# Instruction orders planned anew in a hybrid streaming encoder layer, with no GpSimd weight casts and shorter probability transposes for the first tiles

**Trace summary.** The page is one execution under the profiler, slowest core; times in us unless marked ns, Lnnn a source line. Parts: engine busy times, 40 slices in busy tenths (PEclk is TensorE's granted clock), DMA queues, the critical chain, the costliest instruction groups (busy, mean ns, idle before and its releaser), DMA issues.

```text
span 963.9 us, 33920 instructions; the slowest of 8 cores (948.8 to 963.9 us)
## 1 busy us (share of the span) xinstructions
PE 888.3 (92%) x12992; PEld 639.2 (66%) x12992; DVE 658.3 (68%) x1263; ACT 582.9 (60%) x1166; POOL 265.4 (28%) x444
## 2 busy tenths in 40 slices
PE   5796998899999999999999999999999999899974
PEld 3684654677776677776777777677777776667631
DVE  3567677567776677776677776777777777677733
ACT  5644456556665666666666666566666676666533
POOL 1115324302222322222322232122222222211623
PEclk8888999999999999999999999999999999999988
DMA  8999977567665676666676668677666677777952
GB/s 262 333 306 247 221 118 163 123 122 122 107 126 96 120 127 133 131 135 117 104 126 129 111 125 125 115 136 131 121 123 119 117 127 134 133 129 136 151 99 77
DMA packets 281392, 136.85 MB, mean 142 GB/s; under 512 B 259600, under 2 KB 268048, under 8 KB 278032
## 3 DMA queue, kind: packets, MB, share of 16 engines
q1 hardware_dynamic: 271872, 128.31, 66.3%
q0 software_dynamic: 9360, 6.36, 5.8%
HBM read 57.22 MB, written 19.94 MB: 80 GB/s over the span
## 4 chain that ended last, share of the span: by engine, by line
PE 62%; DMA 18%; SPq 6%; DVE 5%; ACT 5%; issue 4%; POOL 1%; DVEq 0%; ACTq 0%; POOLq 0%
PE bk L575 27%; DMA PT<-Pe 12%; PE bk L671 10%; PE bk L570 5%; PE bk L661 5%; PE bk L658 5%; DMA Wg<-wa 4%; SPq L1191 4%; PE scores L610 3%; PE pv L638 3%; PE bk L681 2%; ACT Pe L796 2%; PE scores L618 1%; ACT late L802 1%; DVE xr L1000 1%
## 5 line engine op out<-in xcount | busy, mean ns | idle before, releaser
L575 PE MATMUL bk<-xsT,Win 128*128 128x128 bf16 x6336 | 395.1, 223 | 14.7 <-POOL Win L1145 4.9
L575 PEld LDWEIGHTS bk<-xsT,Win 128*128 128x128 bf16 x6336 | 372.5, 100 | 26.5 <-issue 16.7
L796 ACT ACTIVATE Pe<-scores,nm 128x640 bf16<-128x640 f32 (+4 forms) x264 | 198.2, 754 | 114.5 <-DVE nm L968 107.2
L968 DVE TENSOR_REDUCE nm<-scores 128x1 f32<-128x640 f32 (+4 forms) x264 | 194.1, 775 | 26.7 <-PE scores L618 21.9
L671 PE MATMUL bk<-Wg,late 128*128 128x512 bf16 x528 | 126.5, 383 | 5.4 <-DMA late<-late 5.1
L570 PE MATMUL bk<-Win,xsT 128*128 128x512 bf16 x528 | 125.8, 383 | 3.1 <-DVE ev L957 2.3
L1000 DVE SCALAR_TENSOR_TENSOR xr<-bk,st,xr 128x512 f32<-128x512 f32 x66 | 49.4, 750 | 104.0 <-PE bk L661 103.9
L1111 POOL TENSOR_TENSOR xr<-xr,gt 128x512 f32<-128x512 f32 x66 | 83.9, 1272 | 41.9 <-DVE gt L1012 41.1
L1077 POOL TENSOR_TENSOR st<-st,cst 128x1 f32<-128x1 f32 x99 | 20.5, 207 | 270.7 <-ACT late L802 151.6
L671 PEld LDWEIGHTS bk<-Wg,late 128*128 128x128 bf16 x528 | 49.3, 98 | 63.2 <-issue 8.3
L570 PEld LDWEIGHTS bk<-Win,xsT 128*128 128x128 bf16 x528 | 48.2, 98 | 54.3 <-issue 5.1
(11 more groups left out here) (126 smaller groups left out, 1105.0 us busy)
## 6 DMA issues: line engine op xcount, KB each, us to landing
xr<-xa SPq DMA_DIRECT2D x33, 512.0 KB, 5.4
ya<-xr SPq DMA_DIRECT2D x33, 512.0 KB, 3.7
Wg<-wa SPq DMA_DIRECT2D x8, 1024.0 KB, 16.1
Wout<-wa SPq DMA_DIRECT2D x6, 1024.0 KB, 11.0
KC<-wa SPq DMA_DIRECT2D x6, 1024.0 KB, 16.3
VC<-wa SPq DMA_DIRECT2D x5, 1024.0 KB, 8.8
pT<-pa POOLq DMA_DIRECT2D x33, 64.0 KB, 2.6
PT<-Pe SPq DMA_TRANSPOSE x132, 4.1
```

What stands on the lines that cost most here:

```text
L575: i = T_.matmul(bank[:, 128 * j:128 * j + 128], lhsT=Win[:, d, f:f + 128], rhs=X[:, d, :], start=(d == 0), stop=(d == 7), skip_group_check ...
L796: S_.activation(out=Pe[:, j % 2, e, lo:640], in_=scores_ps[:, e, lo:640], func=AF.Exp, bias=nm[:, n % 2, h:h + 1], accum_out=su[:, n % 2, ...
L968: V_.tensor_reduce(out=nm[:, n % 2, h:h + 1], in_=scores_ps[:, e, keys_from(n):640], axis=mybir.AxisListType.X, op=ALU.max, negate=True).t ...
```

**Starting point.**

| of the profiled execution (slowest core) | |
|---|---|
| span | 963.9 us (all cores 948.8 to 963.9) |
| PE busy | 888.3 us, 92% |
| DVE, ACT, POOL busy | 658.3, 582.9, 265.4 us |
| chain that ended last, by engine | PE 62%, DMA 18%, SP's queue 6%, DVE 5%, ACT 5% |
| costliest group | projections, L575, 128x128 bf16, 6336 matmuls, 395.1 us |
| PE waited for the probability transposes, whole span | 22.4 + 5.2 us |
| DMA | 136.85 MB, mean 142 GB/s |

**Task.**

```python
xn = rmsnorm(x, norm_in)
h, bg, cg, zc, q, k, v, za = project_in(xn, w_in)        # 1024 -> 8 x 512
yc = bg * short_conv(cg * h, conv_w) * silu(zc)
s = einsum(q, k) * HEAD_DIM ** -0.5 + bias               # own chunk of 64 and the 8 chunks before it
ya = (softmax(s) @ v) * silu(za)
x = x + concat(rmsnorm(yc), rmsnorm(ya)) @ w_out
gate = sigmoid(rmsnorm(x, ple_norm) @ w_ple_gate)
x = x + gate * (p @ w_ple_proj)
y = rmsnorm(x, final_norm)
```

**Modification.** The planner is rewritten: other assumed durations (TAKES, TRANSFER, RELEASE), a transpose that takes longer when an x, weight or output transfer is behind it (LATER), and a due time of its own for every unit instead of formulas per tile: one set for tiles 7 to 26 (STEADY, a period of 25.63 us in place of 25.86), one each for tiles 0 to 6 and 27 to 32 (EDGE), and one for what happens once (ONCE: weight loads, casts, first transposes of x). The dependencies are nearly the same. All five orders come out anew. The nine casts on GpSimd go to VectorE and ScalarE. The probabilities are laid out block first, then head, so that a transpose can take only the blocks that exist. The tables are cut here.

```diff
-CAST_BY = [("DVE", "ACT", "DVE", "POOL" if i >= 24 and i // 4 % 2 else "ACT")[i % 4] if i < 64 else ("ACT", "DVE", "POOL", "DVE")[i % 4] for i in range(NW)]
+CAST_BY = [("DVE", "ACT")[i % 2] for i in range(NW)]
...
-PERIOD = 25.86
+PERIOD = 25.63
+LOOK = {"PE": 0.0, "ACT": 0.0, "DVE": 0.0, "POOL": 0.23, "SP": 0.6}
+EARLY = {"PE": 58.11, "ACT": 35.04, "DVE": 60.0, "POOL": 41.17, "SP": 41.03}
...
+RELEASE = {"PE": 0.2, "ACT": 0.26, "DVE": 0.21, "POOL": 0.22, "SP": 0.1}
...
-TRANSFER = {"L": 3.2, ..., "Tx": 2.0, "TQ": 1.4, "Ty": 1.0, "Tm": 2.0, ...}
-BEFORE, AFTER = 0.6, 1.15
+TRANSFER = {"L": 3.2, ..., "Tx": 1.3, "TQ": 1.6, "Ty": 0.6, "Tm": 1.3, ...}
+BEFORE = {"Tx": 0.95, "TQ": 0.95, "Ty": 0.95, "Tm": 0.95}
+AFTER = {"x": 2.0, "L": 3.6, "Tx": 0.87, "TQ": 0.85, "Ty": 0.87, "Tm": 1.3, "ystore": 1.1, "pT": 3.0}
+LATER = 1.2
...
+def due(u):
+    what, n, j = u
+    key = what + (str(j) if j else "")
+    if u in ONCE:
+        return ONCE[u]
+    if n in EDGE:
+        return EDGE[n][key]
+    return STEADY[key] + PERIOD * n
...
-                times = [(t, work[u][3], u) for u in units for t in (at(u),) if t is not None]
+                times = [(max(t, dues[u] - EARLY[e]), dues[u], index[u], u) for u in units for t in (at(u),) if t is not None]
...
-        Pe = sbt("Pe", [128, 2, 2, 640], BF16)
-        PT = sbt("PT", [128, 2, 2, 5, 128], BF16)
+        Pe = sbt("Pe", [128, 2, 5, 2, 128], BF16)
+        PT = sbt("PT", [128, 2, 5, 2, 128], BF16)
...
-                            i = T_.matmul(pv_ps[:, c:c + 64], lhsT=PT[:, j % 2, e, b, :], rhs=V[:, (n - 4 + b) % RING, c:c + 64],
+                            i = T_.matmul(pv_ps[:, c:c + 64], lhsT=PT[:, j % 2, b, e, :], rhs=V[:, (n - 4 + b) % RING, c:c + 64],
...
-                S_.activation(out=Pe[:, j % 2, e, lo:640], in_=scores_ps[:, e, lo:640], func=AF.Exp, bias=nm[:, n % 2, h:h + 1],
+                S_.activation(out=Pe[:, j % 2, lo // 128:5, e, :], in_=scores_ps[:, e, lo:640].rearrange("p (b k) -> p b k", k=128), func=AF.Exp, bias=nm[:, n % 2, h:h + 1],
...
-                Y_.dma_start_transpose(out=PT[:, j % 2].rearrange("p e b t -> p (e b) t"), in_=Pe[:, j % 2].rearrange("p e k -> p (e k)")).then_inc(s_PT[j % 2], 16)
+                b0 = keys_from(n) // 128
+                Y_.dma_start_transpose(out=PT[:, j % 2, b0:5].rearrange("p b e t -> p (b e) t"), in_=Pe[:, j % 2, b0:5].rearrange("p b e k -> p (b e k)")).then_inc(s_PT[j % 2], 16)
```

More of the change, by code:

```diff
@@ new lines @@
+WARM = 16
+LOADER = "SP"
+TAKES = {"X": 0.45, "P": 1.79, "S": 0.56, "V": 0.29, "st": 0.16, "wo": 1.73, "g": 1.73, "p": 0.43,
[4 rows of a table added]
+RELEASE = {"PE": 0.2, "ACT": 0.26, "DVE": 0.21, "POOL": 0.22, "SP": 0.1}
+AFTER_S = 0.08
+FREE = 6.0, 3.5, 7.2, 6.5, 1.5
+SLOW = (25.0, 1.25), (90.0, 1.02)
+TRANSFER = {"L": 3.2, "gain": 1.6, "rel": 1.2, "x": 1.6, "Tx": 1.3, "TQ": 1.6, "Ty": 0.6, "Tm": 1.3, "ystore": 1.6, "ko": 0.8, "vo": 0.8, "co": 0.3, "pT": 0.5, "ck": 0.9, "cv": 0.9}
+BEFORE = {"Tx": 0.95, "TQ": 0.95, "Ty": 0.95, "Tm": 0.95}
@@ L103, in tenant @@
     return max((b for b in range(c) if PLACE[b] == PLACE[c]), default=None)
[L106 to L123, removed]
@@ L126, in tile_work @@
[L126 to L156, removed]
-        work["gm", n, h] = ([("p", n, h), ("t", n, h)], e + LATE["gm"])
-        work["gx", n, h] = ([("gm", n, h), ("scm", n, 0)], e + LATE["gx"])
-    for h in range(8):
-        j, s = h // 2, S[h // 2] + 0.8 * (h % 2)
-        work["m", n, h] = ([("S", n, j)], s + LATE["m"])
-        work["e", n, h] = ([("m", n, h)] + [("TQ", n - (j < 2), (j - 2) % 4)], s + LATE["e"])
-        if h % 2:
-            work["TQ", n, j] = ([("e", n, h - 1), ("e", n, h), ("V", n, j - 2) if j > 1 else ("V", n - 1, j + 2)], s + LATE["TQ"])
-    for what, count in (("m1", 2), ("t", 2), ("gm", 2), ("gx", 2), ("m", 8), ("e", 8)):
-        for h in range(count):
-            work[what, n, h][0].append((what, n, h - 1) if h else (what, n - 1, count - 1))
-    if keeps(n):
-        work["vf", n, 0] = ([("v", n, 0), ("ko", n, 0)], P["v"] + 6)
-        work["ko", n, 0] = ([("k", n, 0)], P["k"] + 5)
-        work["vo", n, 0] = ([("vf", n, 0)], P["v"] + 7)
-    if n >= NT - 2:
-        work["co", n, 0] = ([("hist", n, 0)], P["c"] + 12)
-    if n == SAMPLE:
-        work["sm", 0, 0] = ([("e", SAMPLE - 1, 7)], S[0])
-    return work
@@ L213, in make_plan, with takes @@
-def make_plan():
+def takes(u):
+    what, n, j = u
+    t = TAKES.get(what, 0.5)
+    if what == "W":
+        return {"DVE": 0.39, "ACT": 0.61}[CAST_BY[n]] if n < 64 else {"DVE": 0.66, "ACT": 1.04}[CAST_BY[n]]
+    if what == "P" and j in ("v", "a"):
+        return 1.73
+    if n < GROUP and what in ("S", "V", "e", "m", "TQ"):
+        least = {"S": 0.33, "V": 0.0, "e": 0.35, "m": 0.1, "TQ": 0.3}[what]
+        return least + (t - least) * (n + 1) / 5
+    if n == SAMPLE and what in ("S", "V"):
+        return {"S": 0.75, "V": 0.73}[what]
+    return t
@@ L214, in make_plan, with transfer, follows @@
+def transfer(u):
+    t = TRANSFER[u[0]]
+    return t * (u[1] + 1) / 5 if u[0] == "TQ" and u[1] < GROUP else t
+def follows():
     work = {}
     for n in range(NT):
-        for u, due in due_times(n).items():
-            work[u] = ("PE", LENGTH[u[0]], pe_needs(u), due, due - AHEAD if n >= GROUP else 0.0)
-        for u, (follows, due) in tile_work(n).items():
-            work[u] = (ENGINE[u[0]], LENGTH[u[0]], follows, due, due - EARLY if u[0] in ("x", "sqx") and n >= GROUP else 0.0)
-    for i in range(NW):
-        c = CHUNK_OF[i]
-        work["W", i, 0] = (CAST_BY[i], {"DVE": 0.47, "ACT": 0.7, "POOL": 1.75}[CAST_BY[i]] * (1.0 if i < 64 else 1.7), [("L", c, 0)] + [("W", max((b for b in range(i) if CAST_BY[b] == CAST_BY[i]), default=-1), 0)], CAST_DUE[0] + CAST_DUE[1] * c, 0.0)
@@ L223, in make_plan @@
-    for n in range(GROUP):
-        work["X", n, 0] = ("PE", LENGTH["X"], pe_needs(("X", n, 0)), due_times(n)["P", n, "q"] - 3.0, 0.0)
-    begin = [("x", 0, 0), ("L", 0, 0), ("L", 1, 0), ("x", 1, 0), ("x", 2, 0), ("L", 2, 0), ("x", 3, 0), ("L", 3, 0), ("rel", 0, 0), ("L", 4, 0), ("L", 5, 0)]
-    for i, u in enumerate(begin):
-        work[u] = ("SP", 0.45, [], i - 40.0, 0.0)
-    for c in range(6, NCHUNK):
-        work["L", c, 0] = (LOADER, 0.45, [("W", i, 0) for i in range(NW) if CHUNK_OF[i] == tenant(c)], c - 40.0, 0.0)
@@ L231, in make_plan @@
-    work["tab", 0, 0] = ("DVE", LENGTH["tab"], [("rel", 0, 0)], 26.0, 0.0)
-    work["mask", 0, 0] = ("DVE", LENGTH["mask"], [("xT", 2, 0), ("xT", 3, 0)], 26.0, 0.0)
-    work["gain", 0, 0] = ("SP", 0.5, [("rel", 0, 0)], 70.0, 60.0)
-    work["gf", 0, 0] = ("POOL", LENGTH["gf"], [("gain", 0, 0)], 80.0, 0.0)
+        keep = keeps(n)
+        for k in KINDS:
+            work["P", n, k] = [("Tx", n, 0), ("xT", n, 0), ("P", n - 1, k), *cast_before(W_IN[k])]
+            work["P", n, k] += {"q": [("S", n - XT, 3)], "k": [("S", n - 2, 3)], "v": [("V", n - 2, 3)], "a": [("V", n - 2, 3), ("P", n, "c")], "h": [("P", n - 1, "c"), ("P", n - 3, "z")], "c": [("P", n, "h"), ("P", n - 3, "z")],
+                                "b": [("P", n, "c"), ("P", n - 2, "z")], "z": [("wo", n - 2, 1), *(("P", n, i) for i in KINDS if i != "z")]}[k]
@@ new lines, in follows @@
+        work["st", n, 0] = [("sqc", n, 0), ("wo", n - 2, 1)]
+        work["sqx", n, 0] = [("x", n, 0), ("X", n - 2, 0) if n <= GROUP else ("Tx", n - 1, 0), ("rx", n - 2, 0)]
+        work["scx", n, 0] = [("rx", n, 0)]
+        work["rx", n, 0] = [("sqx", n, 0)]
+        work["x", n, 0] = [("ystore", n - XS, 0)]
+        if n < GROUP:
+            work["X", n, 0] = [("scx", n, 0), ("xT", n - 2, 0)]
+            work["xT", n, 0] = [("X", n, 0)]
+        else:
+            work["Tx", n, 0] = [("scx", n, 0), ("P", n - XT, "z")]
@@ new lines, in follows @@
+        work["q", n, 0] = [("P", n, "q"), ("S", n - XT, 3)]
+        work["k", n, 0] = [("P", n, "k"), ("S", n - 2, 3) if n >= RING else None, ("vo", n - 1, 0)]
+        work["v", n, 0] = [("P", n, "v"), ("V", n - 2, 3) if n >= RING else None]
+        work["a", n, 0] = [("P", n, "a"), EV]
+        work["sa", n, 0] = [("a", n, 0), ("y", n - 2, 0), ("sa", n - 1, 0)]
+        work["h", n, 0] = [("P", n, "h"), EV]
+        work["u", n, 0] = [("P", n, "c"), ("h", n, 0), ("taps", n - 2, 0), ("hist", n - 1, 0)]
@@ new lines, in follows @@
+        work["hist", n, 0] = [("u", n, 0), ("taps", n - 1, 0)]
+        work["taps", n, 0] = [("u", n, 0), ("sz", n - 2, 0)]
+        work["b", n, 0] = [("P", n, "b"), ("taps", n, 0)]
+        work["z", n, 0] = [("P", n, "z"), EV]
+        work["sz", n, 0] = [("z", n, 0), ("b", n, 0), ("wo", n - 2, 1), ("sqc", n - 2, 0)]
+        work["sqc", n, 0] = [("sz", n, 0), ("st", n - 1, 0), ("X", 3, 0)]
+        work["y", n, 0] = [("e", n, 7), ("V", n, 3), ("sa", n, 0), ("ys", n - 2, 0), ("sqa", n - 1, 0)]
@@ new lines, in follows @@
+        work["sqa", n, 0] = [("y", n, 0), ("ys", n - 1, 0) if n >= GROUP else ("X", 3, 0)]
```

(158 more changed lines are left out.)

54 lines of the change are left out of this document (5 added, 49 removed), and 21 rows, old and new, of tables (EDGE, LENGTH, TAKES).

**Estimate beforehand.** TensorE was taken to bound nearly all of the kernel. From 965 us came off 7 (start), 5 (middle) and 1 (end), giving 952; 1 us back for added casts made 953 us, range 940 to 967.

**After the run.** Run time went down by 1.4%.

The kernel takes 948.40 us (median of 4 runs, 947.10 to 955.02) where the kernel before, beside it, took 963.74 us: a ratio of 0.9862 (95% interval 0.9819 to 0.9906), or 15.3 us less by the medians and 13.3 us by the ratio.

What follows compares the result with a forecast made beforehand.

Steps and rivals of the forecast that it cites:

- What bounds the kernel: 160 to 850 us: TensorE busy 672.53 of 690 us; new orders can give only idle time and the ends' low clock.
- The middle: Values' product waits 16 times for transposed probabilities, 15.4 of 17.5 idle us; a third, 5 us, was counted as gain.
- The start: 20 to 100 us, 17.1 us of TensorE idle: 7 us counted as gain, from casts and earlier transposes.
- the casts: At the start, projections waited 4.9 us for GpSimd's casts; moving these to two other engines was to gain 4 us.
- the shorter transposes: Tiles 0 to 3 lose the volume of 8 of their 16 transposes; earlier transposes were to gain 3 us.
- The end: 900 to 964 us, 20.9 us idle, mostly the last tile's dependent chain, which no order shortens; 1 us counted as gain.
- The added casts: Casts moved onto the busier engines: 1 us put back as a cost.
- Nothing for the layout: No gain or cost counted for the layout, as the blocks keep 128 contiguous elements.
- The strongest way to slower: Middle: transposes land late under load, values' product waits 32 more times, +31 us, 983 us; slower by over 0.5%: chance 0.12.

**Why the prediction was right, and which of its terms were not.**

I had forecast 953 us (940 to 967), 12 us less than the 965 us of before. Measured: 948.40 us, 15.3 us less than the 963.74 us beside it. The direction and the size hold, but three of the terms were off and partly made up for each other, so that the total came this close is in part luck.

**What bounds the kernel.** I had said that TensorE does, and that new orders can only win its idle time and the low clock at the two ends. That holds, with one thing missed: 12,992 matmuls before and after, and in about 18 tiles of the middle the idle time fell from 10.66 to 1.46 us; but the clock was low in the middle too, in one or two short stretches on five of the eight cores before (granted clock 0.50 between 280 and 756 us), and in none after.

**The middle was sized at 5 us and gave 10.8.** This is the step that failed, by its size. I had taken a third of the 15.4 us that TensorE waited for transposed probabilities, without a row behind that share, and expected the rest to come back elsewhere. The main cause of the measured gain is that one spot per tile got room on two queues at once: TensorE's fourth product with the values, whose transpose landed a median of 5.4 us after its issue and 0.14 us before the product, and VectorE's eviction of the b projection, which stood behind the result y of that product. With just these two moved by one place each in 21 tiles of the old orders, the product behind the next tile's z projection and the eviction ahead of y, the kernel took 952.6 us, and the kernel before 960.7 us beside it (ratio 0.9889, 0.9835 to 0.9942), and the middle, from 20% to 80% of TensorE's work, took 520.3 us, against 531.9 us before and 521.1 us with the whole change. The new orders have b's eviction ahead of y too, in 23 of the 25 tiles 4 to 28 (in none before). The product's half alone is worth nothing: with only the product moved the kernel took 961.6 us (ratio 0.9999), since 6.7 us of waits for b's eviction took the place of those for the transposes. That much of "comes back elsewhere" was right, for one queue; a planner that orders all queues does not pay it. From the other side, the new kernel with its third and fourth products three places earlier, and b's eviction still ahead of y, took 963.4 us; the eviction moved alone in the old orders was not run. A wait also costs more than the idle time that the profile shows: 0.17 us more each in that run, and 1.7 us more by estimate where the clock fell behind it.

**The start was sized at 7 us and gave 7.8 in the traces, but not from the parts that I named, so this figure is right by luck.** I had put 4 us on the casts and 3 us on the shorter transposes. With the short transposes and the two moves TensorE was 5.2 us ahead when it had started a fifth of its work, and 6.0 us with short transposes and the casts moved, so the casts bring about 1 us, less than the cores of one kernel differ by: the 4.9 us of waits for GpSimd vanish, but those for ScalarE's casts grow from 4.7 to 6.6 us. In the timed runs less is left: short transposes and moved casts without the new orders gave a ratio of 0.9977 (0.9949 to 1.0004), 5 us at most. What I had missed of the transposes is that one of full size held SP's queue, and the weight loads in it, for 9.87 and 15.56 us; short ones held it for 1.3 to 1.6 us. They do not land much sooner after their issue (median up to 160 us 6.3 us for 7.1). That the queue is the cause is read from these rows; no run parts it from the smaller volume. The new orders add under 2 us at that point, though they begin 7.3 us behind: they send the table of biases and three loads of x ahead of the weights, and ScalarE squares its first x at 14.8 us, not at 7.6 us.

**The end was to give 1 us and took 1 to 4.** I had said that the last tile's chain is not shortened, which is so (20.3 us idle in the last 64 us, 20.9 before). But over the last tenth of the work the new orders need 106.5 us for 102.7 us, and the old ones with the two moves 104.0 us; taken core by core the loss is 1 to 2 us, and the cores of one kernel differ by 7 to 8 us. Of PE's waits there the new one is 2.7 us for keys that ScalarE has yet to evict. That this is all of it wasn't tested.

**The added casts, 1 us.** ScalarE's busy time went from 582.9 to 588.5 us, and none of TensorE's waits in the 18 tiles of the middle is for it; with the old orders their cost lay in the start, in the longer waits for ScalarE's. Nothing for the layout was right as far as the rows go: an exponential of 128x640 takes 786 ns before and 789 ns after.

**The strongest way to slower**, the product waiting in 32 more tiles because transposes land late under load, did not come: the new orders leave the fourth a median of 3.5 us. It was a real danger: the 17 tiles that had that room taken away again cost all of the gain.

**What to carry to other kernels.**

In a kernel that is bound by one engine at 97% in its steady stretch, look for the one wait that comes back in each tile, then follow what stands behind its consumer on the next engine's queue before moving anything: here room for the first alone gave nothing, and room for both 8 us by the medians. A move that gives one transfer room can take it from another that had none: x loaded two places later cost 36 us. And look at how long a transfer that is partly useless holds the queue that issues it: here up to 15.56 us for one.
